# Hybrid layer on eight cores: linear attention's value product reordered to (scores x tokens) x weights, and the state-space sum over the past on both column halves

## The chip, the cores and the metric

One Trainium2 chip, eight cores, each running the same program on its own inputs with no exchange between them. The metric is device time in microseconds (us) of the slowest core. Engines by their names in the profile: PE is TensorE (matmuls), PEld its weight loads, DVE VectorE, ACT ScalarE, POOL GpSimd, SP the engine that issues the weight loads from memory.

## The reference, cut to what matters

One layer on 512 tokens of 1024 channels. Two branches matter here.

```
h = rmsnorm(x) * norm_mix_pre;  proj = h @ w_in
# HGRN2, 8 heads of 128: q, f, i from proj
A       = masked scores of queries against decayed keys
o       = A @ v            # v = i = h @ w_in[:, i columns]
y_hg    = rmsnorm_per_head(o) * gn_w * silu(og)
# Mamba-2: per group g of 4 heads x 64
y       = din * (C_t . B_s * decay) @ X  +  (own chunk part)  +  d_skip * xs
y_ssm   = group_rmsnorm(y * silu(z)) * norm_w
```

A third branch attends to 256 memory tokens. Gates merge the three, an output projection and a gated feed-forward part follow. All is float32.

## The kernel before, in words

Each core owns 64 of the 512 tokens and sees, reversed in time, all tokens up to its own (the array `x_seen`, 4 tiles of 128 tokens x 1024). It computes what needs all tokens (gate `f`, value `V`, convolved `S` channels) for all 512, and the rest for its 64.

**Weights** come as a stream of 234 slabs of 128 x 1024 floats (512 KB). SP issues one load for each slab, in order, into a ring of 12 slots (more slots join late in the program), each as soon as the slab that was in the slot has been used (`load`, line 474 on). A slab is used in one of two ways:

- "A" steps (`all_tokens`): ACT rounds the slab to its high part (`w_hi`, L833), POOL subtracts to get the low part (`w_lo`, L527), and PE makes three fp32r products (high x high, high x low, low x high). `f` and `S` steps have 24 matmuls of 512 columns (L579). The four `V` steps have 96 matmuls of 256 columns each (L562) on two slabs, and leave V = h @ w_i for all 512 tokens in SBUF.
- "B" steps (`own_tokens`): PE multiplies the raw float32 slab with a stationary operand of 64 columns (L628). A float32 matmul shows as two PE instructions. `products` lists for each slab the stationary operand, the columns and the `side`: matmuls with side 0 and side 1 use the two column halves of the array and run at the same time; the halves are added later (ACT copies one to `btmp`, L884, DVE adds, L1198). The `C` step has 96 stationary columns and uses one side.

**Order.** One list, `STEPS`, gives the order for PE, ACT and DVE alike: each engine walks it and does its part of each step, so a wait in one step holds back all later steps of that engine. The stretch at hand runs from `("B","z",0)` to `("A","S",1)`. In it: `dtc` (22 small matmuls, L705, that need `dta_ready` from DVE), `hgB` (DVE scans, L1379), `hgE` (ACT exponentials), `hgC` (keys, L1386), `own`, `own2` (query and key tables of the own chunk: DVE, ACT, DVE), `hgS` and `hgP` (scores, L724 to L734, copied to `AT` by DVE and ACT), `hgO` (output A @ V: 32 float32 matmuls, L743), `dtL` (decays, L715), and between them the B steps z, C and xq.

**State-space part.** `sT` (per group g, 8 times) transposes the convolved channels; DVE scales them to `Xt`, `Xo`, `M` (L1491 to L1514); `sY` on PE sums over the past (4 float32 matmuls of 256 columns, L764, all on one column half, into bank 7) and over the own chunk (4 small ones, L766). DVE then multiplies by `din`, adds, and multiplies by silu(z) (L1491, L1526 to L1530). Between these steps PE makes the 24 `S` products, and DVE the convolution: L1179, three times L1181 and L1189 for each.

Of the kernel before, what the change touches and what calls it, by code (L numbers as in the profile page):

```python
# [217 lines left out]
def layer(nc, x_in, x_own, pre_in, stream, wdt_in, cols_in, rows_in, valid_in, mem_in, memT_in, post_in, fpost_in, out):  # L218
    with ExitStack() as ctx:
# [312 lines left out]
        def _(pe):  # L532
# [14 lines left out]
            def all_tokens(kind, s):  # L547
                n, use = FIRST_SLAB[kind, s], A_USE[kind, s]
                if kind == "V":

                    wait_slab(n)
                    for i in range(TT):
                        if i % 2 == 0:
                            wait(pe, "a_evac", use + i // 2 - 1)
                        c = slice(i * P, (i + 1) * P)
                        for k in range(KT):
                            m, w = n + k // 4, slice(k % 4 * 256, k % 4 * 256 + 256)
                            if i == 0 and k == KT // 2:
                                wait_slab(m)
                            hi, lo = w_hi[ORDER[m] % HI_RING], w_lo[SLOT[m]]  # L560
                            for j, (l, rr) in enumerate(((h_hi, hi), (h_lo, hi), (h_hi, lo))):
                                ins = mm(bank[(use + i // 2) % 2][:, i % 2 * 256:i % 2 * 256 + 256], l[:, k, c],  # L562
                                         rr[:, w], start=k == 0 and j == 0, stop=k == KT - 1 and j == 2)
                                if i == TT - 1 and k == KT - 1 and j > 0:
                                    ins.then_inc(sem("slab_used"), 1)
                        if i == 1:
                            ins.then_inc(sem("v_half"), 1)
                    return
# [1125 lines left out]
```

## Time and profile before

| what | us |
|---|---|
| three runs of the kernel | 565.71, 566.73, 586.12; median 566.73 |
| the profiled execution | 565.6 |
| its span on the slowest core (core 6) | 563.9 |
| spans of the eight cores | 560.4 to 563.9 |

The span runs from the first to the last instruction of a core; the profiled execution's own time is 1.7 us longer. A matmul's busy time in the profile overlaps with that of the next, so what a step takes is read from the distance of starts or from the chain, not from the mean duration.

### The profile page before, as it was taken

How to read it: one execution, taken by the hardware profiler on the slowest of the kernel's cores; microseconds unless marked ns; L12 is line 12 of the kernel's file. 1: busy time of each engine (PE TensorE's matmuls, PEld its weight loads, DVE VectorE, ACT ScalarE, POOL GpSimd, SP SyncE). 2: the span in 40 equal slices, each digit the busy share in tenths (PEclk: the TensorE clock that was granted, in tenths of full speed). 3: DMA queues.
4: the chain of work that ended last, by engine and by line, in shares of the span. 5: the costliest groups of instructions: out<-in, count | busy, mean ns of one | idle time of the engine just before them, and what ended most of it. 6: DMA issues, size and time to landing. Idle time of an engine off the chain costs nothing.

```text
span 563.9 us, 7143 instructions; the slowest of 8 cores (560.4 to 563.9 us)
## 1 busy us (share of the span) xinstructions
PE 517.5 (92%) x2688; PEld 334.6 (59%) x2688; DVE 293.5 (52%) x480; ACT 188.1 (33%) x329; POOL 96.0 (17%) x60
## 2 busy tenths in 40 slices
PE   1799999999999999999999999999999775599995
PEld 1676756886796855766657777865566631233331
DVE  1801233483206356697756748765787755324431
ACT  3632215424302634442346351522222312322221
POOL 2033113203300221331113330110322000000000
PEclk9999999999999999999999999999999866889998
DMA  8956657446455787735869352156999799979991
GB/s 218 334 180 207 233 191 232 179 150 223 117 183 170 234 306 225 264 147 186 272 216 283 125 167 95 54 208 232 304 343 340 256 334 308 341 257 327 343 347 35
DMA packets 35714, 129.22 MB, mean 229 GB/s; under 512 B 4256, under 2 KB 4512, under 8 KB 35424
## 3 DMA queue, kind: packets, MB, share of 16 engines
q1 hardware_dynamic: 35152, 125.88, 66.9%
q10 hardware_dynamic: 528, 2.88, 1.7%
q8 instruction: 22, 0.36, 0.3%
q14 instruction: 12, 0.10, 0.1%
HBM read 128.48 MB, written 0.26 MB: 228 GB/s over the span
## 4 chain that ended last, share of the span: by engine, by line
PE 84%; DVE 6%; ACT 3%; issue 3%; DMA 2%; POOL 1%; SPq 0%; DVEq 0%; ACTq 0%
PE bank L628 31%; PE bank L579 30%; PE bank L562 8%; DMA x_seen<-in_x 2%; PE bank L764 2%; PE bank L636 2%; DVE cv L1181 2%; PE bank L798 1%; PE bank L781 1%; PE bank L743 1%; PE bank L689 1%; PE bank L754 1%; PE bank L757 1%; POOL w_lo L527 1%; PE bank L734 1%
## 5 line engine op out<-in xcount | busy, mean ns | idle before, releaser
L527 POOL TENSOR_TENSOR w_lo<-raw,w_hi 128x1024 fp32r<-128x1024 f32 x38 | 93.1, 2454 | 332.7 <-ACT w_hi L833 332.7
L579 PE MATMUL bank<-h_hi,w_hi 128*128 128x512 f32 (+1 forms) x264 | 105.7, 400 | 2.4 <-issue 2.4
L579 PE MATMUL bank<-h_lo,w_hi 128*128 128x512 f32 (+1 forms) x264 | 102.6, 389 | 0.0
L579 PE MATMUL bank<-h_hi,w_lo 128*128 128x512 f32 (+1 forms) x264 | 102.4, 388 | 0.0
L884 ACT ACTIVATE btmp<-bank 64x512 f32<-64x512 f32 x51 | 29.8, 592 | 143.0 <-PE bank L628 142.7
L628 PE MATMUL bank<-raw,own_st 128*64 128x512 f32 (+1 forms) x288 | 72.7, 598 | 0.0
L1181 DVE SCALAR_TENSOR_TENSOR cv<-xpad,cols,cv 128x512 f32<-128x512 f32 x72 | 70.1, 973 | 2.5
L579 PEld LDWEIGHTS bank<-h_hi,w_hi 128*128 128x128 f32 x264 | 50.9, 193 | 27.0 <-issue 17.0
L579 PEld LDWEIGHTS bank<-h_hi,w_lo 128*128 128x128 f32 x264 | 50.9, 193 | 10.1
L579 PEld LDWEIGHTS bank<-h_lo,w_hi 128*128 128x128 f32 x264 | 50.9, 193 | 8.9
L868 ACT ACTIVATE xpad<-bank 128x512 f32<-128x512 f32 x24 | 14.3, 598 | 101.8 <-PE bank L579 101.8
L628 PEld LDWEIGHTS bank<-raw,own_st 128*64 128x64 f32 (+1 forms) x288 | 23.0, 139 | 37.5 <-issue 36.0
L1179 DVE TENSOR_SCALAR cv<-xpad,cols 128x512 f32<-128x512 f32 x24 | 13.1, 546 | 59.3 <-ACT xpad L868 58.7
L628 PE MATMUL bank<-raw,h_st 128*64 128x512 f32 x176 | 41.7, 622 | 0.8 <-issue 0.8
L833 ACT ACTIVATE w_hi<-raw 128x1024 fp32r<-128x1024 f32 x40 | 41.7, 1053 | 0.3
L562 PE MATMUL bank<-w_hi,h_hi 128*128 128x256 f32 x128 | 37.3, 291 | 0.7 <-POOL w_lo L527 0.7
L562 PE MATMUL bank<-w_hi,h_lo 128*128 128x256 f32 x128 | 36.2, 283 | 0.0
L562 PE MATMUL bank<-w_lo,h_hi 128*128 128x256 f32 x128 | 36.2, 283 | 0.0
L628 PEld LDWEIGHTS bank<-raw,h_st 128*64 128x64 f32 x176 | 12.6, 142 | 22.7 <-issue 22.2
L562 PEld LDWEIGHTS bank<-w_hi,h_hi 128*128 128x128 f32 x128 | 24.5, 192 | 2.2 <-issue 2.2
L562 PEld LDWEIGHTS bank<-w_hi,h_lo 128*128 128x128 f32 x128 | 24.5, 192 | 0.5 <-issue 0.5
L562 PEld LDWEIGHTS bank<-w_lo,h_hi 128*128 128x128 f32 x128 | 24.5, 192 | 0.0
(269 smaller groups left out, 638.7 us busy)
## 6 DMA issues: line engine op xcount, KB each, us to landing
raw<-in_stream SPq DMA_DIRECT2D x234, 512.0 KB, 7.8
x_seen<-in_x SPq DMA_DIRECT2D x4, 512.0 KB, 10.4
memT<-in_memT ACTq DMA_DIRECT2D x1, 1024.0 KB, 7.0
mem<-in_mem ACTq DMA_DIRECT2D x1, 1024.0 KB, 8.0
pre_bc<-in_pre SPq DMA_DIRECT2D x1, 512.0 KB, 8.6
x_tok<-in_x_own ACTq DMA_DIRECT2D x1, 256.0 KB, 6.6
post_bc<-in_post ACTq DMA_DIRECT2D x1, 256.0 KB, 9.1
fpost_bc<-in_fpost ACTq DMA_DIRECT2D x1, 256.0 KB, 10.4
```

The source lines that it names most:

```text
L527: g.tensor_tensor(w_lo[SLOT[n]][:], raw[SLOT[n]][:], w_hi[ORDER[n] % HI_RING][:].bitcast(F32), ALU.subtract).then_inc(sem("lo_pool"), 1)
L562: ins = mm(bank[(use + i // 2) % 2][:, i % 2 * 256:i % 2 * 256 + 256], l[:, k, c], rr[:, w], start=k == 0 and j == 0, stop=k == KT - 1 and ...
L579: last = mm(bank[use % 2][:, c], l[:, w], rr[:, k, c], start=k == 0 and j == 0, stop=k == KT - 1 and j == 2)
L628: last = mm(bank[2 + unit % 2][at, o0:o0 + width], st, raw[SLOT[n]][:, c0:c0 + width], start=first, stop=final)
L636: last = nc.tensor.transpose(bank[b][:, i * m:(i + 1) * m], tok[:, c0 + i * P:c0 + (i + 1) * P], ident[rowsl, rowsl])
L689: last = mm(bank[5][0:H, :], l[:, k, :], rr[:, k, :], start=k == 0 and j == 0, stop=k == KT - 1 and j == 2)
L764: mm(bank[7][0:OWN, 0:GW], CBT[:, t, :], Xt[:, t, :], start=t == 0, stop=t == TT - 1)
L833: f(w_hi[ORDER[n] % HI_RING][:], raw[SLOT[n]][:], ACT.Copy).then_inc(sem("hi_ready"), 1)
L868: ins = f(xpad[s % 2][:, 0:T], b[:], ACT.Copy)
L884: f(btmp[u % 2][dst, :], bank[2 + u % 2][src, :], ACT.Copy).then_inc(sem("b_tmp"), 1)
L1179: ch.step(TS(dst, x[:, 0:T], col("conv", 3 * CONVT + ct), col("cb", ct), ALU.mult, ALU.add))
L1181: last = STT(dst, x[:, d:d + T], col("conv", (3 - d) * CONVT + ct), dst, ALU.mult, ALU.add)
```

## The change

- The value product is made in the other order. V = h @ w_i with h = x * x_rs * pre (x_rs per token, pre per channel), so A @ V = ((A * x_rs) @ x_seen) * pre @ w_i. The four V steps and `hgO` go. The scores are scaled by `x_rs` when they are copied to `AT` (ACT's copies take a scale; DVE gets one more instruction on 64 x 512). Eight steps `ah` k = 0 to 7: PE multiplies the raw tokens `x_seen` (stationary 128 x 128, 4 tiles) with `AT` (512 columns) in float32, and ACT copies the bank to `AH`, scaled by `pre`. Two B steps `hgv` (4 slabs each, one head a slab) then multiply with the weights: 8 matmuls of 128 columns for each slab, stationary 64 columns, alternating sides. The same 8 slabs of weights are read, now as raw slabs without ACT's and POOL's parts.
- `S` 0 moves ahead of `hgS`; the V steps no longer lie between the gate, `C` and `z` steps; `hgn` (the norm of the output) is a step of its own after `z` 3 and reads the summed halves from SBUF; `memT` is loaded after `ah` 7 (it takes the place of `x_seen`); `xpads` and `z_sig` are moved.
- In `sY` the four matmuls over the past alternate between the column halves. ACT copies the upper half to `y_past` (64 x 256), and DVE gets one more instruction, an addition, before the multiplication by `din`.

```diff
 STEPS
-    ("hgL", 0), ("dtd",), ("B", "z", 0), ("hgB", 0), ("hgL", 1),
-    ("A", "V", 0), ("dtc",), ("hgE", 0), ("hgB", 1), ("hgL", 2), ("B", "C", 0), ("hgC", 0), ("hgE", 1), ("hgB", 2), ("hgL", 3),
-    ("A", "V", 1), ("hgC", 1), ("hgE", 2), ("hgB", 3), ("B", "C", 1), ("hgC", 2), ("hgE", 3), ("own",),
-    ("A", "V", 2), ("hgC", 3), ("B", "z", 1), ("own2",), ("T", "C", 0),
-    ("A", "V", 3), ("hgS",), ("B", "z", 2), ("hgP",), ("cconv",), ("B", "z", 3), ("hgO",), ("segin",),
-    ("B", "xq", 0),
-    ("A", "S", 0), ("B", "xq", 1), ("dtL",),
+    ("hgL", 0), ("dtd",), ("B", "z", 0), ("hgB", 0), ("hgL", 1), ("dtc",), ("hgE", 0), ("hgB", 1), ("hgL", 2),
+    ("B", "C", 0), ("hgC", 0), ("hgE", 1), ("hgB", 2), ("hgL", 3), ("hgC", 1), ("hgE", 2), ("hgB", 3),
+    ("B", "C", 1), ("hgC", 2), ("hgE", 3), ("own",), ("hgC", 3), ("own2",), ("xpads",),
+    ("B", "z", 1), ("T", "C", 0),
+    ("A", "S", 0), ("hgS",), ("B", "z", 2), ("hgP",), ("cconv",),
+    ("ah", 0), ("ah", 1), ("ah", 2), ("ah", 3), ("ah", 4), ("ah", 5), ("ah", 6), ("ah", 7),
+    ("segin",), ("B", "hgv", 0), ("B", "hgv", 1), ("B", "z", 3), ("hgn",),
+    ("B", "xq", 0), ("dtL",), ("B", "xq", 1),
...
 PE
+                if kind == "hgv":
+                    return [(UNIT["hgv", c], AH[:, k, 4 * c + j, :], ("ah", k + 1), k * P, P, P * j,
+                             k % 2, k < 2, k >= KT - 2) for k in range(KT)]
...
+            def hg_channels(k):
+                if k == 0:
+                    pe.wait_ge(sem("AT_act"), 4)
+                    pe.wait_ge(sem("AT_dve"), 1)
+                for t in range(TT):
+                    last = mm(bank[4 + k % 4][:], x_seen[:, t, k * P:(k + 1) * P], AT[:, t].rearrange("p h t -> p (h t)"),
+                              start=t == 0, stop=t == TT - 1)
                 last.then_inc(sem("small"), 1)
...
-                    mm(bank[7][0:OWN, 0:GW], CBT[:, t, :], Xt[:, t, :], start=t == 0, stop=t == TT - 1)
+                    mm(bank[7][t % 2 * OWN:t % 2 * OWN + OWN, 0:GW], CBT[:, t, :], Xt[:, t, :], start=t < 2, stop=t >= 2)
...
 ACT
+            def hg_channels(k):
+                wait_small(act, ("ah", k))
+                f(AH[:, k].rearrange("p h t -> p (h t)"), bank[4 + k % 4][:], ACT.Copy, scale=col("pre", k))\
+                    .then_inc(sem("ah"), 1)
+                act.wait_ge(sem("ah"), k + 1)
+                act.sem_inc(sem(f"free{4 + k % 4}"), 1)
+                if k == KT - 1:
+                    act.dma_start(memT[:], memT_in).then_inc(sem("memT_in"), 16)
...
+            def ssm_output(g):
+                wait_small(act, ("sY", g))
+                wait(act, "y_add", g)
+                f(y_past[:], bank[7][OWN:P, 0:GW], ACT.Copy).then_inc(sem("y_past"), 1)
...
 DVE
-                dve.sem_inc(sem("AT_dve"), 1)
+                TS(AT[0:OWN, 0], AT[0:OWN, 0], x_rs[0:OWN, 0:1], None, ALU.mult).then_inc(sem("AT_dve"), 1)
...
-                ch.step(by_head(heads(y, HPG), heads(bank[7][0:OWN, 0:GW], HPG), din[:, hs].unsqueeze(2),
-                                [OWN, HPG, HD]))
+                dve.wait_ge(sem("y_past"), g + 1)
+                TTO(y, bank[7][0:OWN, 0:GW], y_past[:], ALU.add).then_inc(sem("y_add"), 1)
+                dve.wait_ge(sem("y_add"), g + 1)
+                ch.step(by_head(heads(y, HPG), heads(y, HPG), din[:, hs].unsqueeze(2), [OWN, HPG, HD]))
```

## Rows read from the trace of the kernel before

**Rows 1.** The page: busy time of the engines, and the granted clock in 40 slices.
```profile
PE 517.5 (92%) x2688; PEld 334.6 (59%) x2688; DVE 293.5 (52%) x480; ACT 188.1 (33%) x329; POOL 96.0 (17%) x60
...
PEclk9999999999999999999999999999999866889998
```
**Rows 2.** The chain that ended last, from z 0 to S 1 (start, us, what).
```profile
92.42 3.58 PE bank L628 x16
96.00 11.70 PE bank L562 x96
107.70 2.15 PE bank L705 x20
110.08 7.04 PE bank L628 x16
...
182.41 6.87 PE bank L743 x63
...
202.07 3.57 PE bank L715 x8
205.65 5.67 PE bank L579 x24
```
**Rows 3.** The same chain, prices of other float32 matmuls.
```profile
279.84 1.87 PE bank L764 x8
...
320.43 6.91 PE bank L781 x32
...
366.47 3.60 PE bank L628 x32
```
**Rows 4.** Timeline of PE in hgS: 64-column stationary operands, and z 2 behind.
```profile
163.75 0.33 PE L724 MATMUL bank<-QR,KR 128*64 128x64 f32 x2
163.91 0.28 PE L725 MATMUL bank<-QI,KI 128*64 128x64 f32 x2
...
171.46 3.65 PE L628 MATMUL bank<-raw,own_st 128*64 128x512 f32 x16
```
**Rows 5.** Timeline of DVE, 92 to 157 us.
```profile
94.61 2.55 DVE L1356 TENSOR_TENSOR og<-og,og_sig 64x1024 f32<-64x1024 f32 x1 [1.17 <-ACT og_sig L845]
...
100.18 0.09 DVE L1405 MEMSET dta_past<- 64x32 f32 x1
...
101.07 2.34 DVE L1379 TENSOR_TENSOR_SCAN G<-G,seg 128x512 f32<-128x512 f32 x2
...
155.78 0.48 DVE L1440 MEMSET AT<- 64x512 f32 x1
```
**Rows 6.** Timeline of POOL, 92 to 100 us.
```profile
93.72 2.36 POOL L527 TENSOR_TENSOR w_lo<-raw,w_hi 128x1024 fp32r<-128x1024 f32 x1 [3.20 <-ACT w_hi L833]
```
**Rows 7.** Timeline of ACT, the first exponential of the own tables.
```profile
139.73 0.63 ACT L1004 ACTIVATE QR<-KR 128x512 f32<-128x512 f32 x1 [2.59 <-DVEq L1432]
```
**Rows 8.** Windows: length, busy time of PE, PEld, DVE, ACT, POOL; clock, DMA share, GB/s.
```profile
238.00:262.00 24.00, 23.19 (x131) 15.57 (x129) 22.90 (x33) 8.82 (x15) 5.04 (x2) 1.00 0.43 153
262.00:381.00 119.00, 119.00 (x614) 85.39 (x612) 79.04 (x124) 47.02 (x78) 26.56 (x11) 1.00 0.53 177
```
**Rows 9.** Groups by line and form: DVE's part of sY, and ACT's copy of CBT.
```profile
L1526 DVE TENSOR_TENSOR yg<-yg,bank 64x256 f32<-64x256 f32 x8 | 3.3, 412 | 0.3
...
L1068 ACT ACTIVATE CBT<-bank 128x256 f32<-128x256 f32 x8 | 3.0, 372 | 1.6 <-PE bank L757 1.6
```
**Rows 10.** Windows of 1 us around a wait of PE, columns as in rows 8.
```profile
445.00:446.00 1.00, 0.00 (x0) 0.00 (x0) 1.00 (x2) 0.00 (x0) 0.00 (x0) 1.00 0.81 311
446.00:447.00 1.00, 0.00 (x0) 0.00 (x0) 0.24 (x2) 0.74 (x2) 0.00 (x0) 0.61 1.06 315
...
457.00:458.00 1.00, 1.00 (x6) 0.41 (x4) 0.00 (x0) 0.00 (x0) 0.00 (x0) 0.50 1.03 422
...
460.00:461.00 1.00, 1.00 (x7) 0.42 (x4) 0.00 (x0) 0.17 (x1) 0.00 (x0) 1.00 0.81 320
```
**Rows 11.** The page's DMA issues: the weight stream (KB each, median us to landing).
```profile
raw<-in_stream SPq DMA_DIRECT2D x234, 512.0 KB, 7.8
```

More of the change, by code:

```diff
@@ L139 @@
     if _s[0] == "A":
-        A_USE[_s[1:]] = sum(2 if k[0] == "V" else 1 for k in A_USE)
+        A_USE[_s[1:]] = len(A_USE)
     if _s[0] == "B" and (_s[1] != "down" or DOWN[_s[2]][1] == 0):
@@ L159, in banks_of @@
         return ()
-    return {"dt": (5,), "dtT": (5,), "dtc": (6,), "dtL": (4, 5, 6, 7), "hgS": (4, 5, 6, 7), "hgP": (4, 5), "hgO": (6, 7),
+    return {"dt": (5,), "dtT": (5,), "dtc": (6,), "dtL": (4, 5, 6, 7), "hgS": (4, 5, 6, 7), "hgP": (4, 5), "ah": (4 + step[-1] % 4 if kind == "ah" else 4,),
             "sT": (4, 5, 6), "sY": (7,), "mss": (6,), "qkT": (6,), "scores": (4,), "pT": (5,),
@@ L203 @@
 RAW_SLOTS = RAW_RING + sum(m[1] for m in MORE_RAW)
-SPLIT = [n for n in range(NSLABS) if SLABS[n][0] in ("f", "S", "V")]
+SPLIT = [n for n in range(NSLABS) if SLABS[n][0] in ("f", "S")]
 DIRECT = [n not in SPLIT for n in range(NSLABS)]
@@ L548, in all_tokens @@
                 n, use = FIRST_SLAB[kind, s], A_USE[kind, s]
[L549 to L568, printed above, removed]
                 hi, lo = w_hi[ORDER[n] % HI_RING], w_lo[SLOT[n]]
@@ L806, in _ @@
             do = {"A": all_tokens, "B": own_tokens, "T": token_to_channel, "norm": norm_transposes, "dt": dt_product, "dtT": dt_transposes,
-                  "dtc": dt_sums, "dtL": own_decays, "hgS": hg_scores, "hgP": hg_past_scores, "hgO": hg_output,
+                  "dtc": dt_sums, "dtL": own_decays, "hgS": hg_scores, "hgP": hg_past_scores, "ah": hg_channels,
                   "sT": ssm_tokens, "sY": ssm_output, "mss": mem_rstd, "scores": scores, "pT": prob_transposes,
@@ L1020, in hg_past_scores @@
                 for t in (2, 3):
-                    f(AT[:, t].rearrange("p h t -> p (h t)"), bank[2 + t][:], ACT.Copy).then_inc(sem(f"free{2 + t}"), 1)
+                    f(AT[:, t].rearrange("p h t -> p (h t)"), bank[2 + t][:], ACT.Copy,
+                      scale=x_rs[:, t:t + 1]).then_inc(sem(f"free{2 + t}"), 1)
                 for b in (4, 5):
@@ L1024, in hg_past_scores @@
                 act.sem_inc(sem("AT_act"), 2)
+            def hg_channels(k):
[6 more added lines that the diff above has]
+                    act.dma_start(memT[:], memT_in).then_inc(sem("memT_in"), 16)
             def hg_norm():
-                wait_small(act, ("hgO",))
-                act.dma_start(memT[:], memT_in).then_inc(sem("memT_in"), 16)
+                act.wait_ge(sem("b_evac"), UNIT["hgv", 1] + 1)
                 for h in range(GROUPS):
-                    c = slice((h % 4) * P, (h % 4 + 1) * P)
-                    ch.did(f(hg_junk[:, h * P:(h + 1) * P], bank[6 + h // 4][0:OWN, c], ACT.Square,
+                    ch.did(f(hg_junk[:, h * P:(h + 1) * P], y_tok[:, h * P:(h + 1) * P], ACT.Square,
                              accum_out=hg_ss[:, h:h + 1]))
@@ L1137, in _ @@
                   "ogsilu": og_silu, "hgL": hg_log, "hgE": hg_exp, "dt": dt_softplus, "dtc": dt_decays,
-                  "dtL": own_decays, "own": own_exps, "hgS": hg_scores, "hgP": hg_past_scores, "hgO": hg_norm,
+                  "dtL": own_decays, "own": own_exps, "hgS": hg_scores, "hgP": hg_past_scores, "ah": hg_channels, "hgn": hg_norm,
                   "cconv": c_sigmoid, "mst": mem_rstd, "mss": mem_rstd_columns, "zsilu": z_sigmoid, "gsig": gate_sigmoid,
-                  "sT": ssm_tokens, "memload": mem_load, "pexp": soft_max,
+                  "sT": ssm_tokens, "sY": ssm_output, "memload": mem_load, "pexp": soft_max,
                   "tailload": tail_load, "sflush": lambda: conv_sigmoid(3 * GROUPS - 1), "ssmn": ssm_norm,
@@ L1608, in _ @@
                   "hgA": hg_gate, "hgB": hg_sums, "hgC": hg_keys, "dtT": dt_softplus, "dtd": dt_decay_rates, "dtc": dt_decays,
-                  "own": own_exponents, "own2": own_tables, "hgS": hg_scores, "hgO": hg_norm, "cconv": c_conv, "segin": seg_inputs,
+                  "own": own_exponents, "own2": own_tables, "hgS": hg_scores, "hgn": hg_norm, "xpads": conv_edges, "cconv": c_conv, "segin": seg_inputs,
                   "zsilu": z_silu, "sT": ssm_tokens, "sY": ssm_output, "qkT": qk_channel, "scores": score_maxima, "pnorm": prob_norm,
```

62 lines of the change are left out of this document (21 added, 41 removed).

## The prediction, made before the changed kernel ran

> **What bounds the kernel now.** I read the page first: PE is busy for 92% of the span, and the granted clock is in its upper level until the last fifth of the program [rows 1]. Then the chain that ended last, in order of time: from 92 us to 206 us it is PE and little else [rows 2]. So in this stretch a matmul taken away is time gained, as long as nothing else becomes late. Then the timelines of DVE, ACT and POOL over the same stretch, to see what the V steps cover today [rows 5 to 7]; then windows over the rest, to see where DVE would bind if PE got quicker [rows 8]; and last windows of 1 us around a wait of PE, for the clock [rows 10].
>
> The profiled execution took 565.6 us, 1.7 us over its span; the median of the runs shown is 566.73. The sum below is made against 565.6. About 2% (11.3 us) is what a measurement of this kernel can tell from no change.
>
> **PE work that goes.** A V step is 96 matmuls in 11.5 to 11.7 us; the first is in [rows 2]. Four make 46.1 us. hgO is 6.9 us (L743) [rows 2]. Beside these, about 1.2 us of the 109.65 from 96.00 to 205.65 is left over when all steps are added, a wait before the last V step. Together 54.2 us, all of it on the chain.
>
> **PE work that comes.** `ah` is 32 float32 matmuls with 128 stationary and 512 moving columns, which the trace does not show. Nearest: 16 such matmuls of 256 columns took 6.91 us, 0.432 each (L781, 32 instructions) [rows 3]; hgO's 64 instructions of 128 columns 6.87 us, 0.107 each, so 0.43 at 512; and C, 8 matmuls of 512 columns on one side, 7.04 us, 0.88 each, start-up of the step included [rows 2]. By hgO's rate 64 instructions make 27.5 us, by L781's 27.6, by C's 28.2. I take 27.5.
>
> `hgv` is 64 float32 matmuls, 128 instructions, of 128 columns with 64 stationary columns on alternating sides. Unseen too. From below: wv's 32 instructions of 256 columns on alternating sides took 3.60 us, 0.112 each [rows 3]; half the columns, 0.056, makes 7.2 us. From above: without any overlap an instruction costs what hgO's did, 0.107 (6.87 us over 64), so 13.7 us. Between: two instructions with 64 stationary columns start 0.16 us apart in hgS (163.75 to 163.91), 0.08 each with only 64 moving columns, so there the load of the stationary operand sets the pace [rows 4]; that gives 10.2 us. I take 0.07, 9.0 us, between the floor and that row. The Trainium skill (TensorE: Matmul & The Clock Gate, section LDWEIGHTS) says the load goes by the stationary operand's columns, at 1.2 columns a nanosecond, an estimate of 53 ns here and 6.8 us for all 128; by it the sum would be 2.2 us lower than mine, by [rows 4] 1.2 us higher.
>
> **Waits that come, since V no longer covers the vector chain.**
> - `dtc` now stands right behind z 0, which ends at 96.0 [rows 2], but `dta_ready` came at 100.27 [rows 5]. Part of that goes: the multiplication of og took 2.55 us beside POOL's subtraction for a V slab, 93.72 to 96.08 [rows 5, 6], and without it should take about 1.3; ACT too loses its V slab's conversion ahead of it, about 0.9. I get 98.2, a wait of 2.2 us (bounds 1.2 and 4.3).
> - `hgS` needs the own tables. DVE's queue from z 0 to there: four `hgB` of about 2.9 (2.34 in the scans [rows 5]), four `hgC` of 1.2, `own` 2.2, then ACT's four exponentials of 0.63 [rows 7], then `own2` 3.1, which ended with the memset at 156.3 [rows 5] (the durations without a row are from the same timeline). They are not free-running: `hgC` 0 stands behind C 0's release and `hgE` 1 to 3 behind ACT's copies of C. Put in order, C 0 ends at 107.5, hgB 2 at 112.3, hgB 3 at 116.2, own at 119.7, the exponentials at 122.3, own2 at 125.4; POOL's subtraction for S 0 falls at about 116 to 118.6, on top of hgC 2 and own, and adds some 1.5 (it added 1.3 to og). PE is there at 124.8: a wait of about 2.2 us (0 to 6).
> - `ah` 0 follows `hgP` at once and needs ACT's two copies of 0.6: 1.2 us.
> Queued behind these waits on PE is everything else, so they count in full: 5.6 us. Behind ACT's wait for the convolution of C, which now stands ahead of its eight copies to AH, is only bank 4's second use 13.8 us later, so it costs nothing; if that cover went, a late copy would hold `ah` 4.
>
> Stretch: -54.2 + 27.5 + 9.0 + 5.6 = **-12.1 us**. S 1 should start near 193.5 instead of 205.65 [rows 2].
>
> **Edits at nothing.** S 0, z, C, xq, dtL only change places. ACT's scale costs no time; DVE's extra instruction on AT (about 0.4) ends before ACT's hgP copies. The norm of the output is needed only at the transposes after S 1. The weight stream: the same 234 slabs [rows 11], but 8 slabs that were used over 46 us go in 9. During `hgP` and `ah`, some 31 us, the ring of 12 fills: all of hgv and z 3. Behind it xq 0, xq 1 and S 1 are loaded as slots come free; at about 1.5 us a slab (512 KB at some 340 GB/s, the DMA rate at its busiest) and with memT's 1 MB, S 1's slab lands near 189 and its parts are ready near 193, just in time. If it is late: 1 to 2 us.
>
> **sY on both halves.** Eight times 1.87 us for eight instructions [rows 3]; packed, at 0.112, 0.9 us: 0.95 less each. Against it DVE gets one addition of 0.41 (as L1526) behind ACT's copy of about 0.4 (as L1068) [rows 9].
> - In sY 0, DVE is the bound: 22.90 us of 24 busy [rows 8]. PE's gain is lost in its next wait for DVE, and the addition costs 0.45.
> - In sY 1, 2, 3 and 5, PE binds (DVE 79 of 119 [rows 8]): 0.9 each, 3.6 together. In sY 4, transposes that use bank 7 follow 3.6 us later; DVE frees it about 0.3 too late: 0.6.
> - sY 6 lies where PE is idle and DVE works [rows 10]: +0.45. sY 7: 0.65 gained.
> Sum **-4.0 us** (bounds -6 and +2, the latter if DVE's addition and ACT's copy are on the path everywhere).
>
> **The clock.** In the trace a wait of PE from 444.3 to 447.9 brought the granted clock from the upper (2.4 GHz) to the lower level (1.2 GHz) at about 446.6; with two more waits it stayed there until steady work from 456 had brought it back by 460 [rows 10]. The V stretch had no wait over 2 us and no fall. The new wait before dtc is followed by dtc's 22 tiny matmuls, which give the array little to do; the one before hgS by matmuls of 64 columns. A fall costs half of the 3.4 us or more of steady work that it took to recover, 1.7 us, and up to 3 if the small matmuls fall into it. I put one fall at 0.8, the other at 0.5, 2.5 us each: **+3.3 us** (0 to 6). The Trainium skill (TensorE: Matmul & The Clock Gate, section HAM oscillation — how this bites in real kernels) speaks against the change here: a kernel whose matmul bursts are separated by waits is throttled anew at each. By that rule both spells come, +5.0, and the sum ends 1.7 us higher.
>
> **Sum.** 565.6 - 12.1 - 4.0 + 3.3 = 552.8. Half of the 1.1 us between this execution and the median added, the time on record is 553.5 us. Own range 548 to 558.
>
> **Rivals.**
> 1. *The vector chain becomes the bound in earnest.* DVE and ACT are in one order with PE, and each copy of C delays the exponentials behind it; if own2 ends 5 us later than I say and hgv runs unpacked (13.7 instead of 9.0), 553.5 + 5 + 4.7 = 563. For it: DVE's work before hgS is dependent from end to end. Against: the trace has every duration of it, and wv ran packed. With only one of the two, 558. Chance 0.17.
> 2. *The state-space edit gives nothing.* DVE's longer chain eats PE's gain in each group: 553.5 + 4.0 = 557.5; at the bound +2, 559.5. For it: the window at 238 to 262. Against: DVE has 40 us of slack in the next 119. Chance 0.15.
> 3. *Slower: the clock stays low through `ah`.* If the small matmuls of hgS and hgP do not bring the clock back after the wait, and neither do the eight steps, `ah` takes 55 instead of 27.5 us: 553.5 + 27.5 = 581. It decides from 16 us of work done at half the clock beyond my 3.3 (553.5 + 12.7 is the time before). Against: steady work raised it within 4 us [rows 10], and `ah` is the steadiest there is. Chance 0.03.
> 4. *More gain:* no fall of the clock and hgv at its floor: 553.5 - 3.3 - 1.8 = 548.5. Inside my case.
>
> My case holds 0.65. **Faster by over 2%** (below 555.4) 0.62, counting that part of my own range lies above the line and that small misses of rivals 1 and 2 stay below; **within 2%** 0.35; **slower** 0.03. Range 546 to 562: low end with all waits at their lower bounds (-4) and no fall of the clock (-3.3), high end near rival 1.
>
> **What would show it.** The next profile should have: no L562 group; POOL near 77 us busy (8 of its 40 slabs gone); `ah` at 27.5 us of chain; hgv at 7 to 10; PE waits of about 2 us before L705's and L724's matmuls with a clock window below 1.00 near one of them; S 1 near 195 (193.5 and part of the clock's cost); L764 in 0.9 us; PE's wait for qk_tok near sY 0 longer by about 1 us. Wrong would be: hgS starting after 131, hgv above 11 us, a wait of PE for a raw slab over 2 us before S 1, or the distance from S 1 to the end unchanged.

## The result, and the profile after

The changed kernel took 572.6 us in the median of four runs (571.1 to 573.9); the ratio of its time to that of the kernel before is 1.011, 95% interval 1.009 to 1.014. The forecast was 553.5 (546 to 562): the time is outside the range, and the sign is wrong (1.1% more is within the 2% to which the forecast gave a chance of 0.35; "slower" had 0.03). The profiled execution took 572.1 us, its span is 569.9 on core 2 (560.0 to 569.9 over the cores). In some later runs the cores of one die had a lower granted clock for long stretches and took some per cent longer; where no ratio is given below, marks of cores without this up to the mark are compared, above all the start of S 23, the last of the 24 S products.

The page of the kernel after, against [rows 1]:

```profile
PE 507.9 (89%) x2432; PEld 304.3 (53%) x2432; DVE 293.3 (51%) x490; ACT 186.8 (33%) x331; POOL 75.7 (13%) x51
...
PEclk9999999895799988999999999999999865889999
...
GB/s 192 327 235 214 196 188 255 227 292 35 148 0 0 269 327 338 286 183 148 205 309 231 177 142 154 39 187 247 302 338 330 280 304 312 354 242 321 337 353 39
```

Less work, more time: PE is busy 10 us less, although what it does at the lower clock counts longer, and POOL lost its eight slabs as forecast. The clock row has hollows in its 8th, its 10th and 11th and its 15th and 16th slice (14.2 us each) that the kernel before has not. The row of GB/s goes to zero in its 12th and 13th slice (157 to 185 us), and then stands among its highest.

The chain that ended last, core 2, against [rows 2] (start, us, what):

```profile
97.67 2.42 PE bank L687 x20
100.31 8.75 PE bank L610 x16
...
128.44 0.50 DVE AT L1426
129.24 0.44 PE bank L706 x2
...
142.19 0.43 PE bank L709 x2
142.62 4.75 PE bank L610 x16
147.37 3.73 PE bank L716 x32
151.12 0.70 ACT AT L995
...
152.52 30.72 PE bank L724 x64
183.24 8.21 PE bank L610 x132
191.45 16.15 DMA raw<-in_stream
207.62 1.06 ACT w_hi L815
208.69 2.51 issue
211.20 8.23 PE bank L558 x24
```

Each piece is the expected one, but stretched: C 8.75 us instead of 7.04 [rows 2], hgS (129.24 to 142.62) 13.4 instead of 7.7, z 2 4.75 instead of 3.58, `ah` (L724) 30.7 instead of 27.5. S 1 starts at 211.20 and takes 8.23 instead of 5.67 [rows 2]. PE's waits in this stretch, by what ended them (us in total, times, longest):

```profile
PE bank L558 <- issue: 4.0, 1, 4.0
PE bank L706 <- DVEq L1428: 3.5, 1, 3.5
PE bank L687 <- DVE dta_past L1391: 2.0, 1, 2.0
PE bank L610 <- DMA raw<-in_stream: 1.9, 3, 1.0
PE bank L724 <- ACT AT L995: 1.4, 1, 1.4
```

Windows of core 2 (us, busy time of PE, PEld, DVE, ACT, POOL, granted clock, DMA share, GB/s):

```profile
98.00:102.00 4.00, 4.00 (x24) 2.91 (x24) 3.73 (x11) 1.41 (x3) 0.00 (x0) 0.82 0.97 354
102.00:106.00 4.00, 4.00 (x8) 1.41 (x8) 2.38 (x3) 1.06 (x2) 0.00 (x0) 0.75 0.44 150
...
132.00:136.00 4.00, 4.00 (x20) 3.41 (x20) 0.73 (x1) 0.00 (x0) 0.00 (x0) 0.50 0.00 0
136.00:140.00 4.00, 4.00 (x21) 3.41 (x22) 0.00 (x0) 0.00 (x0) 0.00 (x0) 0.50 0.00 0
...
152.00:156.00 4.00, 3.48 (x4) 1.51 (x5) 3.58 (x18) 0.66 (x2) 0.00 (x0) 0.50 0.54 214
156.00:160.00 4.00, 4.00 (x8) 1.68 (x7) 0.69 (x1) 2.33 (x3) 0.00 (x0) 0.68 0.00 0
160.00:164.00 4.00, 4.00 (x11) 1.80 (x10) 0.00 (x0) 0.69 (x1) 0.00 (x0) 1.00 0.00 0
```

Behind each of the three waits (dtc's at 95.6, hgS's at 125.8, `ah`'s at 151.1) the clock is at its lower level: PE waits 6.9 us and works on at half speed behind each wait. And the last column, GB/s, is zero in hgS (132 to 140 us) and, from 156 us on, in `ah`: the ring is full and nothing is loaded.

For all later comparisons I add up windows of 2 us on each core: *idle* is the window less PE's busy time, *clock loss* its length times one minus the granted clock. From 90 to 260 us:

| kernel | idle, all cores | clock loss, all cores | S 23 starts |
|---|---|---|---|
| before | 1.4 to 1.5 | 0.0 | 433.5 to 436.4 |
| after | 10.5 to 12.8 | 10.2 to 17.1 | 431.0 to 441.4 |

### The profile page after: what moved, and what is told of

Its sections match the earlier page's. It is cut to its first block, busy times and chain, and to the rows that moved or that the text cites. A ratio compares the mean times of both kernels' runs of the same rounds, so it can differ in the third digit from the quotient of the medians.

```text
span 569.9 us, 6656 instructions; the slowest of 8 cores (560.0 to 569.9 us)
## 1 busy us (share of the span) xinstructions
PE 507.9 (89%) x2432; PEld 304.3 (53%) x2432; DVE 293.3 (51%) x490; ACT 186.8 (33%) x331; POOL 75.7 (13%) x51
## 4 chain that ended last, share of the span: by engine, by line
PE 75%; DVE 11%; DMA 5%; issue 5%; ACT 4%; SPq 0%; DVEq 0%; ACTq 0%
PE bank L558 30%; PE bank L610 28%; PE bank L724 5%; DMA raw<-in_stream 3%; DMA x_seen<-in_x 2%; DVE cv L1167 2%; PE bank L618 2%; PE bank L780 1%; PE bank L763 1%; PE bank L671 1%; PE bank L735 1%; PE bank L738 1%; PE bank L708 1%; DVE G L1365 1%; PE bank L745 1%
## 5 line engine op out<-in xcount | busy, mean ns | idle before, releaser
L526 POOL TENSOR_TENSOR w_lo<-raw,w_hi 128x1024 fp32r<-128x1024 f32 x30 | 72.8, 2429 | 357.7 <-ACT w_hi L815 357.7
L858 ACT ACTIVATE btmp<-bank 64x512 f32<-64x512 f32 x53 | 31.0, 592 | 144.2 <-PE bank L610 143.6
L610 PE MATMUL bank<-raw,own_st 128*64 128x512 f32 (+1 forms) x288 | 75.8, 614 | 1.9 <-DMA raw<-in_stream 1.9
L842 ACT ACTIVATE xpad<-bank 128x512 f32<-128x512 f32 x24 | 14.3, 598 | 96.5 <-PE bank L558 96.5
L815 ACT ACTIVATE w_hi<-raw 128x1024 fp32r<-128x1024 f32 x32 | 33.6, 1054 | 11.2 <-DMA raw<-in_stream 10.8
L724 PE MATMUL bank<-AT,x_seen 128*128 128x512 f32 x64 | 30.7, 644 | 1.4 <-ACT AT L995 1.4
L610 PEld LDWEIGHTS bank<-raw,h_st 128*64 128x64 f32 x176 | 12.6, 142 | 22.6 <-issue 22.1
L724 PEld LDWEIGHTS bank<-AT,x_seen 128*128 128x128 f32 x64 | 13.2, 208 | 18.3 <-issue 16.8
L610 PE MATMUL bank<-raw,sm_st 128*64 128x512 f32 x64 | 18.8, 736 | 4.5 <-issue 4.5
L1184 DVE TENSOR_TENSOR a_up<-bank,btmp 64x512 f32<-64x512 f32 x11 | 7.5, 683 | 26.5 <-ACT btmp L858 26.5
L663 PE MATMUL bank<-ident,xn 128*128 128x128 f32 x32 | 7.8, 425 | 15.0 <-DVE xn L1306 12.6
## 6 DMA issues: line engine op xcount, KB each, us to landing
x_seen<-in_x SPq DMA_DIRECT2D x4, 512.0 KB, 10.6
```

The costliest lines, as they stand in the source:

```text
L526: g.tensor_tensor(w_lo[SLOT[n]][:], raw[SLOT[n]][:], w_hi[ORDER[n] % HI_RING][:].bitcast(F32), ALU.subtract).then_inc(sem("lo_pool"), 1)
L610: last = mm(bank[2 + unit % 2][at, o0:o0 + width], st, raw[SLOT[n]][:, c0:c0 + width], start=first, stop=final)
L663: last = nc.tensor.transpose(bank[4 + 2 * (t % 2) + k // 4][:, k % 4 * P:(k % 4 + 1) * P], xn[t % 2][:, k * P:(k + 1) * P], ident[:])
L724: last = mm(bank[4 + k % 4][:], x_seen[:, t, k * P:(k + 1) * P], AT[:, t].rearrange("p h t -> p (h t)"), start=t == 0, stop=t == TT - 1)
L815: f(w_hi[ORDER[n] % HI_RING][:], raw[SLOT[n]][:], ACT.Copy).then_inc(sem("hi_ready"), 1)
L842: ins = f(xpad[s % 2][:, 0:T], b[:], ACT.Copy)
```

## The experiments

Causes to tell apart: **A**, PE's waits bring the clock down; **B**, the stream of weights (full ring during `ah`, then many slabs at once); **C**, the sY edit. The reordered kernels also hold ACT back by one semaphore wait ahead of the first sigmoid of the convolution (e9, e14 and e15 by another ahead of S 0); the cuts below leave these out.

**e1_fill, e2_spread, e3_both.** e1 puts idle matmuls into three waits, e2 moves four steps between the `ah` steps, so that slabs are used there; e3 has both.

```diff
e1: + keep_busy(10) ahead of dtc's wait, 15 ahead of hgS's, 6 ahead of ah's
+def keep_busy(n):
+    for i in range(n):
+        mm(bank[7][:], h_hi[:, 0, 0:P], h_hi[:, i & 1, :], start=True, stop=True)
e2:
+    ("ah", 0), ("ah", 1), ("B", "z", 3), ("ah", 2), ("B", "gate", 0), ("ah", 3), ("ah", 4), ("B", "gate", 1), ("ah", 5),
+    ("A", "S", 1), ("ah", 6), ("ah", 7),
+    ("segin",), ("B", "hgv", 0), ("B", "hgv", 1), ("hgn",), ("B", "xq", 0), ("dtL",), ("B", "xq", 1), ("A", "S", 2),
```

> The changed kernel with idle matmuls (products of h_hi that nobody reads) in the three places where TensorE waits: 10 before dtc's, 15 before hgS's and 6 before ah's wait. Nothing else changes. Theory A (the clock): the three falls of the granted clock go, C 0 takes 7.0 us instead of 8.75, hgS 7.7 instead of 13.3, z 2 3.6 instead of 4.75, ah 27.5 instead of 30.7; with the waits themselves unchanged S 1 starts 10 to 13 us earlier and the kernel takes 559 to 563 us, faster than the kernel before. Theory B (the weight stream alone is what ended late): the slabs behind hgv land when they land, the stretch is as long as before the edit, and the time stays within 2 us of 572. If the loads simply follow the earlier hgv, A's number holds and B is still open.

> The changed kernel with z 3, gate 0, gate 1 and S 1 moved in between the eight ah steps, so that the ring of slabs turns over while ah runs; the waits in front of dtc, hgS and ah stay. Theory B (weight stream): the 5.9 us of waiting for slabs in xq 0 and before S 1, and the 2.6 us that S 1 lost at half the clock behind them, go: 563 to 566 us. Theory A alone (the clock falls before ah are all of it): 570 to 573, no change. The clock falls at 97 to 105 and 127 to 145 us must still be there in both.

> Both edits together. If A and B are separate costs they add: 572 - 11 - 8 = 553 us, 550 to 556, and what the prediction said of TensorE's work alone would be right. If they are one cost seen twice, it equals the better of the two single edits, about 561.

Measured: e1 571.3 us profiled, clock loss between 90 and 180 us 0.0 to 1.7 (after: 10.2 to 15.4), hgS 7.7 and `ah` 27.5. Its chain on core 0, the earliest:

```profile
144.59 27.47 PE bank L732 x64
172.06 8.20 PE bank L610 x131
...
180.27 12.33 DMA raw<-in_stream
...
192.62 1.07 ACT w_hi L823
193.69 2.51 issue
196.19 7.34 PE bank L558 x24
```

S 1 starts 5.9 us earlier than on the same core after (202.05), but behind the same slab wait, and at the low clock. In the mean of the eight cores S 23 starts 9.4 us earlier than after. The time of 559 to 563 us that I expected did not come: cores 0, 1, 6 and 7 end at 553.1 to 559.7, under the 560.4 to 563.9 of the kernel before, but cores 2 to 5 take 140 to 141 us behind S 23 instead of 128 to 130, with a granted clock of 0.81 from 500 us on where cores 0 and 1 have 1.00, and end at 567.1 to 569.2. The fillers are not free either: on core 2 the own tables are ready at 125.8 and hgS starts at 127.7.

e2, 570.4 to 577.9: all three falls stay, and on four of eight cores a wait of 2.5 to 3.2 us for a slab stays, now ahead of S 2; S 23 starts 3.3 us earlier in the mean. e3, 561.9 to 563.1: slow windows before 240 us on cores 1, 5 and 7 alone, S 23 at 420.9 to 430.9, 10.6 us earlier in the mean. The two edits alone make 9.4 and 3.3, 12.7 together, so their gains overlap in part, and on top of e1 the spread order gives 1.2 us; the 550 to 556 us that I expected if they add up were missed. The times of e1 and e3 differ by more, 9 us, because of e1's long stretch behind S 23. e3's 562 us are 0.8% under the kernel before. My expectation that spreading alone would remove the slab wait was wrong: `DMA raw` still stands ahead of S 2 on four cores of e3 (12.8 to 13.6 us from its issue to its landing).

**e4_sy_only, e10_no_sy: cause C.** e4 is the kernel before with the sY edit alone; e10 the changed kernel with it alone undone (four matmuls on one half, no `y_past`); after_again is the changed kernel beside it.

```diff
e10:
-   mm(bank[7][t % 2 * OWN:t % 2 * OWN + OWN, 0:GW], CBT[:, t, :], Xt[:, t, :], start=t < 2, stop=t >= 2)
+   mm(bank[7][0:OWN, 0:GW], CBT[:, t, :], Xt[:, t, :], start=t == 0, stop=t == TT - 1)
```

> The kernel before with the state-space edit alone (sum over the past on both column halves, ACT's copy, VectorE's addition). The prediction's own sum says 4.0 us less, 562 of 566. The rival that VectorE eats the gain says 0 to 1 us less or even more time. From the trace of the changed kernel, 3.9 us were gained between S 7 and S 23, 0.5 lost at sY 0 and 1.3 lost behind sT 7: 2.1 us less.

> The changed kernel with the sY edit alone undone: all four matmuls over the past on one column half, no y_past, no extra addition. By the traces so far the edit is worth 3.9 us between S 7 and S 23, costs 1.9 between S 1 and S 7 (0.45 where no clock fall follows the wait for qk_tok) and 1.3 behind S 23: undone, the kernel should be 0.5 to 3 us slower than the changed one run beside it. Rival 2 of the prediction (the edit gives nothing or loses): the same time within 0.5 us, or faster.

> The changed kernel once more, unaltered, beside e10 and e11 on the same chip, for the comparison: 571 to 574 us as before, PE's wait for the own tables and hgS at half the clock on all cores, S 1 between 202 and 213 with the late one of two neighbouring cores waiting for its slab. It would tell against both theories if the falls of the clock or the late slabs appeared on other steps than before.

Measured, e10's chain behind sT and sY against that of the changed kernel (core 0 and core 2):

```profile
278.24 1.87 PE bank L747 x8
280.11 0.60 PE bank L751 x8
```

```profile
288.39 1.01 PE bank L745 x8
289.40 0.60 PE bank L747 x8
```

The four matmuls over the past take 1.01 instead of 1.87 us. From S 7 to S 23: 173.9 us on cores 0 to 3 of e10 and 173.9 before, 169.9 on three of these four cores of after_again (170.9 on the fourth): 4.0 us for the edit. From S 1 to S 7 it costs: 57.1 in e10, 58.0 in after_again (means of cores 0 to 3). e4 shows why: PE's wait for `qk_tok` near sY 0 grew from 0.8 to 2.1 us, and the clock fell behind it on all eight cores, so that the stretch S 1 to S 7 took 58.3 to 59.0 instead of 56.8. The total times of these three (576.2 to 625, 595.8 to 603.5, 589.3 to 601.0) say nothing of 3 us. Up to S 23, e4 is 2.3 us ahead of the kernel before in the mean of eight cores, and e10 is 2.1 us behind after_again on cores 0 to 3 (which in both runs had 15 to 30 us at a granted clock of 0.81 ahead of S 1). C is answered by these marks: up to S 23 the edit is worth 2 to 3 us, and it is not a cause of the loss. after_again has its three falls and its late slab on the same steps as the changed kernel.

**e5_real: real work as cover.** e2's order, with z 1 ahead of dtc, z 2 ahead of hgS, z 3 and gate 0 around hgP.

```diff
+    ... ("hgB", 0), ("hgL", 1), ("B", "z", 1), ("dtc",), ...
+    ("T", "C", 0), ("A", "S", 0), ("B", "z", 2), ("hgS",), ("B", "z", 3), ("hgP",), ("B", "gate", 0), ("cconv",),
+    ("ah", 0), ("ah", 1), ("ah", 2), ("B", "gate", 1), ("ah", 3), ("ah", 4), ("ah", 5),
+    ("A", "S", 1), ("ah", 6), ("ah", 7),
```

> The spread order of e2, with the kernel's own work as cover in the place of idle matmuls: z 1 ahead of dtc, z 2 ahead of hgS, z 3 between hgS and hgP, gate 0 between hgP and ah. Theory A (a wait of PE with light matmuls behind it brings the clock down; anything that keeps PE at work through it prevents this): the waits before dtc and hgS fall under 0.5 us, no window below 0.95 between 96 and 160, hgS 7.7 us again, ah 27.5; time 562 to 564, like e3_both, which had idle matmuls and the same order. Rival (float32 matmuls with 64 stationary columns are themselves too light to hold the clock, and e1 and e3 were helped by the wide idle matmuls): the falls stay, hgS above 11 us, time 568 to 571 like e2_spread.

Measured: 556.8 us in the profiled execution, S 23 at 418.2 to 425.3, better than expected. The waits before dtc and hgS are gone, hgS takes 7.7 us, `ah` 27.5. One wait came instead, 4.2 us ahead of the transposes of C, with a fall behind it (clock loss 1.7 to 3.4 up to 180 us on all cores): the vector chain is as long as before, only its end is now ahead of another step.

**e6_late_memT, e11_mix_only, e7_mix: cause B.** e6: memT's load (1 MB) is issued behind S 7. e11: only the order behind `ah` is mixed. e7: e3 with both.

```diff
e11:
+    ("segin",), ("B", "hgv", 0), ("A", "S", 1), ("B", "hgv", 1), ("hgn",), ("dtL",), ("B", "z", 3),
+    ("A", "S", 2), ("B", "xq", 0), ("T", "hg", 0), ("B", "gate", 0), ("A", "S", 3), ("B", "xq", 1), ...
e7:
+    ("segin",), ("B", "hgv", 0), ("A", "S", 2), ("B", "hgv", 1), ("hgn",), ("dtL",), ("B", "xq", 0),
+    ("A", "S", 3), ("T", "hg", 0), ("B", "xq", 1), ("T", "xq", 0), ...
```

> The changed kernel with one edit: memT's load is issued in the step after S 7 and not behind ah 7. Theory B1 (memT's 1 MB is what pushes the slabs behind hgv late): the wait before S 1 and its slow clock go, S 1 starts 3 to 6 us earlier on the cores that were last, and the time falls by 3 us or more, to about 569. Theory B2 (the burst of 16 slabs after a stream that stood still, with neighbouring cores drawing at once, is the cause; memT is 2 slabs' worth in it): S 1 starts 1 to 2 us earlier at most on the late cores, the time stays within 2 us of the changed kernel's 572.

> The changed kernel with only the order behind ah changed: hgv 0, S 1, hgv 1, dtL, z 3, S 2, xq 0, gate 0, S 3, xq 1, gate 1, so that raw slabs are not asked for 16 at a time; waits ahead of ah and memT stay. If the burst is the cause of the late slab: no wait of PE for a raw slab above 1 us between 180 and 230, no clock fall at S 1, the late cores 1, 2 and 4 gain 6 to 8 us against the changed kernel and the time falls to 564 to 567, the falls of the clock ahead of ah still there. Rival (the stream is short over the whole stretch, so the wait moves to a later slab): a wait of 3 us or more for raw remains and the time stays above 569.

> e3_both plus two edits: memT's load late as in e6, and the steps behind ah mixed so that no more than 4 raw slabs follow each other without an S step (hgv 0, S 2, hgv 1, dtL, xq 0, S 3, xq 1). Theory B2 (the burst of raw slabs is the stream's cause): no wait of PE for a raw or split slab above 0.7 us between 150 and 230, no fall of the clock there, and 2 to 4 us less than e3_both (562.1): 558 to 560. Rival (the stream is at its mean rate all along, so that what isn't lost here is lost at the next slabs): the waits for raw come a few steps later in the same sum, and the time stays at 561 to 563.

Measured, e6: its total times (588.5 to 614.9) can't be compared, but the stretch from hgv's first matmul to S 1 can, as it lies behind the falls ahead of `ah`. Core 2 of e6 (183.24 and 211.20 on this core of the changed kernel, above):

```profile
179.92 14.19 PE bank L610 x159
...
203.63 7.31 PE bank L558 x24
```

This stretch takes 22.1 to 24.0 us on cores 0 to 3, 6 and 7, 23.4 in the mean (on 4 and 5 the granted clock was at 0.8 throughout), against 23.9 to 28.1, 26.5 in the mean, in the changed kernel. So memT has 3 us of it, more than the 1 to 2 of theory B2; but S 1 still waits 1.7 to 2.6 us on five of the six, and runs at the low clock on four, which B1 had gone. e11: no wait for a slab at all, no fall from 176 to 224 us, and hgv's first matmul to S 4 takes 50.9 to 52.2 us on cores 0 to 3 (52.7 to 57.7, in the mean 55.3, in the changed kernel): the order behind `ah` alone gains some 3.5 us, short of the 6 to 8 expected, and the rival's later wait of 3 us does not come. Windows of core 3 of e11 (columns as in e13's below):

```profile
224.00:228.00 4.00, 2.49 (x18) 1.00 1.00 329
228.00:232.00 4.00, 3.91 (x10) 0.57 1.03 335
```

PE waits 1.6 us near 226 us, and its clock falls there. This wait is not one for a slab: the mixed order puts the transposes of xq directly ahead of `wk`, whose first matmul starts when DVE has copied them.

```profile
227.30 0.69 DVE L1259 COPY xq_st<-bank 128x512 f32<-128x512 f32 x1
```

```profile
228.09 3.26 PE L608 MATMUL bank<-raw,xq_st 128*64 128x512 f32 x8 [1.61 <-issue]
```

e7: no wait for a slab at all, idle 6.8 and clock loss 0.0 to 1.7 on cores 2 to 5 up to 260 us, S 23 at 422.4 to 428.4 there where these cores of e3 have 423.2 to 430.4: the cores are closer together, their mean is 2.0 us earlier.

**e8_mix_sy: sY 0 and sY 6 on one half.** e7 with the edit left out in these two groups.

```diff
+ONE_HALF = (0, 6)
+    if g in ONE_HALF:
+        mm(bank[7][0:OWN, 0:GW], CBT[:, t, :], Xt[:, t, :], start=t == 0, stop=t == TT - 1)
```

> e7_mix with sY 0 and sY 6 as in the kernel before (all four matmuls over the past on one column half, no y_past), the other six groups on both halves. Theory C (in sY 0 DVE is the bound, its addition makes PE wait longer for qk_tok and the clock falls in that wait; sY 6 lies on DVE's chain): 1.5 to 2.5 us less than e7_mix, and the clock in the window behind sY 0 near 1.00. Rival (PE's wait for qk_tok is there anyway and the clock falls with 0.8 us of wait as with 2.1): within 0.6 us of e7_mix.

Measured: PE's wait for `qk_tok` is 0.8 us again instead of 2.1, and S 7 starts 0.4 us earlier behind S 4, no more: in e7 the clock had not fallen behind this wait on any of cores 0 to 5 but core 4. The 1.5 to 2.5 us are refuted for these; the edit costs 0.4 us there, and 1.5 to 2.1 where the clock falls (e4, and core 4 of e7).

**e12_fill_hgS, e13_light: what must the cover be?** Into hgS's wait alone e12 puts e1's 15 wide idle matmuls, e13 24 float32 ones with 64 stationary and 64 moving columns.

```diff
e13:
+        mm(bank[7][0:OWN, 0:OWN], x_seen[:, 0, 0:OWN], x_seen[:, 1, 0:OWN], start=True, stop=True)
```

> The changed kernel with 15 wide idle matmuls (128 x 512) ahead of the wait before hgS alone; the waits before dtc and ah stay bare. Theory A, that each wait brings its own fall: a fall at 96 to 106 (behind dtc's wait) and one at 150 to 158 (ah's) stay, none between 124 and 148, hgS 7.7 us instead of 13.3, clock deficit between 90 and 180 us (the sum over windows of length times one minus granted clock) smaller by 5 to 9 us than the changed kernel's 7 to 12. Rival, that the one long stretch of low clock comes from the first fall and drags on: hgS stays above 11 us.

> The same place as in e12, but the idle matmuls are as light as hgS's own: 24 float32 ones with 64 stationary and 64 moving columns, 3.9 us at the full clock. Theory A1 (the fall comes from PE standing still; any work in the wait prevents it): as e12, hgS 7.7 us. Theory A2 (light matmuls count as little work: the clock falls in them as it does in a wait, and hgS's own 64 instructions can't bring it back, which is why the changed kernel's hgS ran at half the clock to its end): the fall stays, hgS at 12 us or more, and the filler itself shows the lower clock.

Measured, e13 on core 2: the filler in the chain (L684), then windows (us, PE busy, granted clock, DMA share, GB/s):

```profile
127.34 2.98 PE bank L684 x48
```

```profile
98.00:102.00 4.00, 4.00 (x25) 0.87 0.89 329
102.00:106.00 4.00, 4.00 (x8) 0.70 0.48 179
...
128.00:132.00 4.00, 4.00 (x56) 1.00 0.15 60
132.00:136.00 4.00, 4.00 (x35) 1.00 0.00 0
```

The fall behind dtc's bare wait is there, 0.87 and 0.70; from 128 us on, through the light filler and hgS, the clock is at its upper level and hgS takes 7.7 us. Clock loss from 90 to 180 us is 1.7 in e13 on every core and 1.7 to 5.1 in e12 (after: 10.2 to 15.4). So A1 holds and A2 falls: these light matmuls hold the clock. They did not fill the whole wait: PE stood still for 1.5 us ahead of them (in e1 and e12 too), where it had stood still for 3.5, and this brought no fall. I was wrong that `ah`'s fall would stay: its wait is as long as before (1.4 us), but it brings a fall on three cores of e12 and on none of e13. S 23 is at 426.6 to 435.0 in e12, at 424.1 to 431.3 in e13; the slab wait ahead of S 1 stays in both.

**e9_best, e15_best_again, e14_best2: everything together.** Real work as cover, slabs used during `ah`, mixed order behind it, late memT, sY 0 and sY 6 on one half; e15 is e9 once more, e14 also covers `ah`'s wait and has S 2 among the `ah` steps.

```diff
e9:
+    ("A", "S", 0), ("T", "C", 0), ("B", "z", 2), ("B", "z", 3), ("hgS",), ("B", "gate", 0), ("hgP",), ("cconv",),
e14:
+    ... ("hgS",), ("B", "gate", 0), ("hgP",), ("B", "gate", 1), ("cconv",),
+    ("ah", 0), ("ah", 1), ("ah", 2), ("A", "S", 1), ("ah", 3), ("ah", 4), ("ah", 5), ("A", "S", 2), ("ah", 6), ("ah", 7),
```

> Everything that the runs so far speak for, in one kernel: real work as cover (z 1 ahead of dtc, S 0 ahead of the transposes of C, z 2 and z 3 ahead of hgS, gate 0 ahead of hgP), the mixed order behind ah and the late memT of e7, and sY 0 and sY 6 on one half. If the three causes are independent (PE's waits and the clock; the burst of slabs; DVE's chain at sY 0), what each gave adds up: against e5_real (undisturbed 556.8) the wait of 4 us before the transposes of C goes (2 to 3 us), S 1 to S 3 lose their slab wait on every core, spans within 4 us of each other, time 552 to 555. Rival (DVE's convolution chain between S 4 and S 5 sets the end of this stretch, whatever PE does ahead of it): no better than e5_real's fastest cores, S 5 at 248 or later, time 556 to 558.

> e9_best once more, unaltered, to have a comparison with the kernel before where the chip allows it: undisturbed cores at 544 to 550 us as in its first run, 2.5 to 3.5% under the kernel before, S 5 at 247 to 250, no wait of PE for a raw slab.

> e9_best with the steps in an order that also covers the last waits seen there: gate 1 behind hgP (covers 1.4 us for the scaled scores), S 1 and S 2 both among the ah steps (more slabs used while the ring would stand full), the transposes of hg between xq 1 and those of xq (1.6 us). If PE's waits are what is left to gain: idle between 90 and 260 us falls from 5.1 to about 2.5 us, S 5 starts at 245 to 246 instead of 248, spans of undisturbed cores 541 to 546, and the time of an undisturbed run 545 to 551. Rival (DVE's chain between S 4 and S 5 absorbs it): S 5 at 248 as before, spans like those of e9_best's undisturbed cores, 544 to 550.

Measured (what my expectations call the start of S 5 is that of S 7: S 5 and S 6 are no pieces of their own in most of these chains): e9's cores 0 to 3 have spans of 543.8 to 551.6 and S 7 at 247.5 to 250.4. e15: 562.3 to 563.5 us, ratio to the kernel before on the same chip 0.976 (0.973 to 0.979), S 23 at 416.6 to 421.7. e14: 561.0 to 563.1 us, ratio 0.974 (0.964 to 0.983), idle 0.2 at most and clock loss 0.0 on all eight cores up to 180 us, S 7 at 244.3 to 249.7 (e15: 246.6 to 251.8), S 23 at 414.3 to 419.7. Its chain on core 4:

```profile
144.89 10.50 PE bank L723 x24
155.38 5.48 PE bank L557 x24
160.87 10.30 PE bank L723 x24
171.17 5.49 PE bank L557 x24
176.66 6.87 PE bank L723 x16
183.52 7.33 PE bank L609 x128
190.85 3.57 PE bank L696 x8
```

No piece is stretched and none is a wait. Behind 216 us the waits are back: two of 1.6 to 2.4 us, ahead of steps that need DVE's copies, so that e14's idle time up to 260 us is 4.2 to 5.0 us, not the 2.5 expected, beside e15's 5.1. Both miss the forecast of 545 to 551 (e14) and the spans of 544 to 550 (e15), since the stretch behind S 23 took some 140 us on all cores of e14 and on six of e15, at the same 0.81, and 127 to 129 elsewhere; the kernel before took 576.4 at best on that chip, against 565.7 in its first runs. So the change, ordered so, does beat the kernel before, by 2.4 to 2.6% against two runs of it; whether by more than 2% stays open in e14, whose interval reaches 0.983.

| kernel | S 23 starts | mean of 8 cores | behind S 23 | time | against before |
|---|---|---|---|---|---|
| before | 433.5 to 436.4 | 435.2 | 127 to 128 | 566.7 | |
| after | 431.0 to 441.4 | 437.4 | 128 to 130 | 572.6 | 1.011 |
| e1, waits covered | 425.1 to 430.6 | 428.0 | 128 to 141 | 571.3 to 573.0 | |
| e3, and slabs used in `ah` | 420.9 to 430.9 | 426.8 | 128 to 129 | 561.9 to 563.1 | |
| e5, real work as cover | 418.2 to 425.3 | 421.6 | 128 to 129 | 556.8 | |
| e15, all | 416.6 to 421.7 | 419.1 | 127 to 141 | 562.3 to 563.5 | 0.976 |
| e14, all, and `ah`'s wait covered | 414.3 to 419.7 | 417.0 | 139 to 141 | 561.0 to 563.1 | 0.974 |

## Why the prediction was wrong, step by step

The forecast for the end of this execution was 12.8 us below before; it came 6.0 above (span 569.9 against 563.9). (The time on record, 553.5, should be 553.4 by its own last step, 552.8 and half of 1.1.) The 18.8 us between them fall, on core 2, to these parts: stretch to S 1 14.3 (beyond the forecast's own 3.3 us of clock), S 1 to S 7 2.6, S 7 to S 23 0.3, behind it 1.5.

- **PE work that goes and comes: right.** `ah` at the full clock 27.5 us (e1), as forecast; hgv 7.3 us, at the lower bound of the forecast and not the 9.0 I took. The timeline of PE shows it, against the 0.08 us between starts in [rows 4]:

```profile
183.17 7.28 PE L610 MATMUL bank<-raw,AH 128*64 128x128 f32 x127
```

  That is 0.057 us each. The Trainium skill (TensorE: Matmul & The Clock Gate, section LDWEIGHTS) gives the load by columns, an estimate of 53 ns; here it was nearer than the row that I weighed it against. This row can't tell whether the load or the 128 moving columns set the pace.
- **Waits: nearly right.** dtc 2.0 (forecast 2.2), `ah` 1.4 (1.2), hgS 3.5 (2.2). own2 ended at 128.9 on core 2, 3.5 us later than the forecast's 125.4. From dtc to there the forecast has 27.2 us; it took 31.2 on core 2, and 29.5 in e1, where C ran at the full clock: 1.7 us are the low clock in C, and 2.3 the vector chain itself, mis-sized. PE came 1.0 us later too. So of rival 1's late own2, 5 us, 3.5 came; its other part, hgv unpacked, did not.
- **The clock: failed, the largest term.** I forecast 3.3 us, from two falls at 2.5 each and their chances. Three falls came on seven of eight cores, and two on core 6. On core 2 the stretched pieces sum to C 1.7, hgS 5.7, z 2 1.2, `ah` 3.2: 11.8 us, and S 1 another 2.6. The step that failed is "half of the 3.4 us or more of steady work that it took to recover": taken from one spell in the tail [rows 10], where steady heavy work followed. Behind hgS's wait came 64 small matmuls, and the clock stayed at 1.2 GHz to their end and into z 2. What a fall costs here is half of all that PE does until it rises, and that was 14 to 17 us of slow time behind hgS's wait. e1, e12 and e13 show that PE's standing still is the cause, e5 that the kernel's own work cures it: with the waits covered, S 23 comes 9.4 us earlier in the mean (e1). The rule of the Trainium skill that I set beside it (TensorE: Matmul & The Clock Gate, section HAM oscillation — how this bites in real kernels), that a kernel whose bursts are parted by waits is throttled at each, agrees with the three falls here, and with e14, which has no such wait and no fall up to 180 us; it does not hold for `ah`'s wait of 1.4 us in e13, behind which no core's clock fell. Rival 3, the clock low through `ah`, was the wrong place: `ah` lost 3.2 us of its 27.5, hgS 5.7 of its 7.7.
- **The stream of weights: failed, an edit that I put at nothing.** "S 1's slab lands near 189 and its parts are ready near 193, just in time" reckoned with steady loading at 340 GB/s from hgv's start at 174. But the ring was full and the stream stood from 156 to 184 us; S 1's load could be issued only at 191.45, when the ninth slab from hgv's first was used, and it landed 16.2 us later, against a median of 7.8 [rows 11], behind 8 slabs and memT. All cores began such bursts within 6.3 us of each other. PE waited 1.9 us for raw slabs and 4.0 for S 1's parts, behind its late slab, and the clock fell behind the second wait; a wait of over 2 us for a slab before S 1 was among the prediction's own signs of being wrong. e6 gives memT 3 us of this, e11 shows that the order behind `ah` alone removes the slab waits, worth some 3.5 us; e2, with slabs used in `ah` alone, keeps one on four cores.
- **sY: right in size.** Forecast -4.2 from S 7 to S 23 and +0.45 near sY 0; measured -3.9 to -4.0 and +0.4, but +1.5 to +2.1 where the longer wait for `qk_tok` brought the clock down: the same term as above. Rival 2 is refuted by e10 and e4. Behind S 23 the changed kernel takes 1.3 us more than before (forecast 0.2 less). This was not taken apart: e8 leaves out sY 6's addition, and its cores 0 and 1 still take 129.0 and 129.2 us there.

## What to carry to other kernels

Before removing work from the engine that bounds, ask what it covered: the V steps hid the vector chain, kept the clock up and used slabs at the pace of the stream, and losing these cost more than the change saved on PE. Price a new wait of PE as the wait plus half of what PE does until its clock is back, and put work that is ready (not filler) into it. When a long step uses nothing from a prefetched ring, spread the users of the ring over it, don't ask for all its slabs at once behind it, and keep other large loads out of the refill.

## What the hardware showed that I had not expected

- The same wait of 1.4 us ahead of `ah` brought the clock down on seven of eight cores of the changed kernel, on three of e12, on none of e13 and on five of e15; a wait of 0.8 us did so on two cores of e1. What decides it is open: hgS ran at the full clock in e12, e13 and e15 alike.
- A core that refilled its ring while its neighbour still stood moved some 400 GB/s, as in 184 to 188 us core 0 (413) beside core 1 (16), and core 3 (403) beside core 2 (125). From 192 to 200 us, when all eight refilled, each moved 240 to 350.

```profile
184.00:188.00 4.00, 4.00 (x77) 1.00 0.50 125
```

```profile
184.00:188.00 4.00, 4.00 (x74) 1.00 1.00 403
```

  (core 2, then core 3 of the changed kernel; us, PE busy, granted clock, DMA share, GB/s.) Much of this window's difference is core 2's own later start: its first load of the refill was issued at 184.48. Core 3 started S 1 at 205.5, core 2 at 211.2, and 2.7 of these 5.7 us are there already when hgv starts (180.55 and 183.24). Whether the two share a path, or all eight cores one, was not isolated.
